# Hybrid mixer and hierarchical MoE on one Trainium2 core: g_ffn multiplies moved to ScalarE, squares in PSUM, h scaled in another order, table loads moved, operand buffers re-laid

## Chip, cores and metric

The kernel runs on one core of a Trainium2 chip. The metric is the device time of one execution in microseconds (us), the median over runs.

## What is computed

One decoder layer for 256 tokens of 1024 channels: a mixer with two branches (an RG-LRU recurrence and a causal convolution of width 31), then a mixture of 32 experts, of which each token takes two of one group, and a last RMS norm. Everything is float32. Cut to what matters here:

```python
def token_mixer(u, ...):
    z = u @ w_in                                    # 1024 x 6144
    u_rnn, u_gelu, c_val, c_gate, z_ga, z_gb = jnp.split(z, SPLITS, axis=-1)
    h = rg_lru(causal_depthwise_conv(u_rnn, ...), ...)
    y_a = (h * jax.nn.gelu(u_gelu)) @ w_rnn_out
    c = causal_depthwise_conv(c_val * jax.nn.sigmoid(c_gate), ...)
    y_b = jax.nn.silu(layer_norm(c, ...)) @ w_conf_out
    mixed = jax.nn.sigmoid(z_ga) * y_a + jax.nn.sigmoid(z_gb) * y_b
    return mixed @ w_out

def hierarchical_moe(u, w_group_router, ..., w_expert_router, ..., w_gate, w_up, w_down):
    g_logits = t @ w_group_router + b_group_router        # softmax, top 1 of 4
    e_logits = t @ w_expert_router + b_expert_router      # in the group: softmax, top 2 of 8
    for e in range(32):
        hid = silu(t @ w_gate[e]) * (t @ w_up[e])
        out = out + combine[:, e:e+1] * (hid @ w_down[e])

h = h + token_mixer(rms_norm(h, g_mix), ...)
h = h + hierarchical_moe(rms_norm(h, g_ffn), ...)
return rms_norm(h, g_final)
```

## The kernel before

Each of the five engines has its own queue, written out by hand, with semaphores between them; no scheduler changes the order. The engines are PE (TensorE), DVE (VectorE), ACT (ScalarE), POOL (GpSimd) and SP, which issues nearly all DMAs.

**The mixer.** Channels lie on the partitions in KC = 8 chunks of 128, with the T = 256 tokens along the free axis. The weights come in panels of 1 MB (128 x 2048). Each panel and each activation is split into a rounded high part (ACT: `weight_hi`, line 754; `bufA_r`, line 908) and a low part (POOL line 701, or DVE `weight_lo`, line 1019; `operand_lo`, line 1025), and `split_products` (lines 1516 to 1518) multiplies high by high, high by low and low by high: 24 matmuls of 256 columns for a chunk of 128 output channels. There are nine matrix products of 8 chunks. Six have `u_hi` and `u_lo` as moving operands (15.9 to 152.6 us). Then follow `w_rnn_out` (`bufA_r` and `bufG_r`, to 176.6), `w_conf_out` (`cpad_r` and `bufC_r`, to 199.4) and `w_out` (`bufA_r` and `gateA_r`, 199.4 to 232.0 us).

**The place of the change.** In the product with `w_out`, PE writes chunk c to PSUM bank 4 + c % 2 (`pe_wout`). DVE adds it to the residual `xT` (line 1211, `dve_h`), ACT squares the sum (line 918, `act_ssq`) and DVE adds the squares up in `lnw` (line 1209, `dve_sq`). Behind chunk c, from c = 2 on, PE computes the router's logits of chunk c - 2 (`logits`, line 1621), with the router's weights `wrt` as the other operand. They have to be multiplied by `g_ffn` first:

```python
                if c == 0:
                    v.wait_ge(router_in, 64)
                    for k in range(KC):
                        v.tensor_scalar(wrt[:, k, :], wrt[:, k, :], par[:, k, R_GFFN:R_GFFN + 1], None, ALU.mult
                                        ).then_inc(dve_gw, 1)
```

PE waits for `dve_gw` behind chunk 2. PE also waits for `dve_h` of chunk c - 2 before it writes the bank again. POOL computes the low parts of the last two panels of `w_out` at that time.

**Router and first gather.** After the last chunk PE copies h to token-major form in PSUM (line 1664, `pe_h_in`), and ACT scales it into `hn` (line 925, `act_scaled`), of which PE takes the tokens of each expert's slots by matmuls with the 0/1 matrix `sel` (line 1725). `hn` has its columns sorted by channel modulo 8, as the experts' weights lie in memory; the helper `by_stride` writes them so. Meanwhile DVE chooses groups and experts (lines 1230 to 1306) and fills `sel`. ACT computes two exponentials for the combine weights (lines 930 and 932). Then it copies the gathered tokens into `xslot` with a scale (line 943, `act_xslot`), which PE needs both for the banks of further gathers and for the gate products.

**The experts.** In five groups, with gate and up products (line 1764), down products (line 1824) and scatter (line 1697). Their weights, 96 MB, pass through a ring of 22 places of 1 MB, which SP refills when PE has freed a place. The first refills wait for `pe_gate_part` and `pe_gu_half`, the halves of the first gate product.

**Memory.** `MIXER` lists the mixer's buffers; each is allocated twice at the same address, as float32 and as its rounded form (`_r`). When the mixer is done its memory goes to the experts' buffers (`ring_high`, `ring_gain`, `hn`, `ring_out`, `xslot` and more), and `gap` puts `ring_gain` exactly on `bufD`.

## Time and profile before

| | |
|---|---|
| Median of 3 runs | 457.35 us (456.43 to 457.84) |
| The profiled execution: its time, its span | 453.75 us, 451.1 us |
| Busy share of the span: PE, DVE, ACT, POOL | 94%, 54%, 45%, 35% |
| The chain that ended last, by engine | PE 71%, DVE 9%, DMA 8%, ACT 4% |
| DMA | 143.03 MB, 317 GB/s on average |
| Mean granted clock of PE | 0.976 of full speed |

The profile is of one execution. The span runs from the first to the last instruction; the execution's own time has 2.65 us more around it. A busy share is an average over stages that have different limits. The chain is followed back from the last instruction through what released each one. A granted clock of 1.00 is 2.4 GHz, 0.50 is 1.2 GHz. The two numbers at the start of a timeline row are start and duration in us; several instructions of a kind are merged in one row with their count, and in brackets stand the idle time ahead of it and who ended it. All times are on the clock of the span.

### The profile page before, as it was taken

How to read it: one execution, taken by the hardware profiler on the slowest of the kernel's cores; microseconds unless marked ns; L12 is line 12 of the kernel's file. 1: busy time of each engine (PE TensorE's matmuls, PEld its weight loads, DVE VectorE, ACT ScalarE, POOL GpSimd, SP SyncE). 2: the span in 40 equal slices, each digit the busy share in tenths (PEclk: the TensorE clock that was granted, in tenths of full speed). 3: DMA queues.
4: the chain of work that ended last, by engine and by line, in shares of the span. 5: the costliest groups of instructions: out<-in, count | busy, mean ns of one | idle time of the engine just before them, and what ended most of it. 6: DMA issues, size and time to landing. Idle time of an engine off the chain costs nothing.

```text
span 451.1 us, 9387 instructions
## 1 busy us (share of the span) xinstructions
PE 421.9 (94%) x3722; PEld 346.2 (77%) x3722; DVE 245.5 (54%) x535; ACT 202.9 (45%) x335; POOL 156.2 (35%) x97
## 2 busy tenths in 40 slices
PE   8999999999999999995998899988969999999992
PEld 8899999998999999995997646643636576666751
DVE  3989999999999967879246411211101211211115
ACT  7764556849986498443128123220303132132013
POOL 4399998885999686008000000000000000000001
PEclk9999999999999999998899999998969999999997
DMA  8997888861765688959476999999999999999972
GB/s 295 280 282 251 291 298 287 292 200 63 203 192 182 223 317 280 369 186 399 187 295 271 357 424 418 417 425 411 421 421 421 422 419 421 421 421 418 419 290 94
DMA packets 58770, 143.03 MB, mean 317 GB/s; under 512 B 5044, under 2 KB 43964, under 8 KB 47976
## 3 DMA queue, kind: packets, MB, share of 16 engines
q1 hardware_dynamic: 58712, 142.44, 83.3%
q8 instruction: 29, 0.48, 0.4%
q14 instruction: 13, 0.11, 0.1%
q10 hardware_dynamic: 16, 0.00, 0.0%
HBM read 141.39 MB, written 1.05 MB: 316 GB/s over the span
## 4 chain that ended last, share of the span: by engine, by line
PE 71%; DVE 9%; DMA 8%; ACT 4%; SPq 4%; issue 2%; POOL 1%; POOLq 0%; ACTq 0%; DVEq 0%
PE ps L1764 14%; PE ps L1516 12%; PE ps L1518 12%; PE ps L1517 12%; PE ps L1725 8%; PE ps L1824 6%; DMA ring<-in_w_up 4%; PE ps L1697 3%; DVE wrt L1215 2%; PE ps L1467 2%; DMA ring<-in_w_in 2%; DMA ring<-in_w_rnn_out 1%; ACT xslot L943 1%; POOL ring_r L701 1%; SPq L537 1%
## 5 line engine op out<-in xcount | busy, mean ns | idle before, releaser
L701 POOL TENSOR_TENSOR ring_r<-ring,ring_r 128x1024 fp32r<-128x1024 f32 x58 | 147.4, 2577 | 49.8 <-ACT ring_r L754 49.4
L1516 PE MATMUL ps<-u_hi,ring_r 128*128 128x256 f32 x368 | 102.3, 278 | 1.0 <-ACT bufC L842 0.5
L1518 PE MATMUL ps<-u_hi,ring_r 128*128 128x256 f32 x368 | 101.7, 276 | 0.0
L1517 PE MATMUL ps<-u_lo,ring_r 128*128 128x256 f32 x368 | 101.7, 276 | 0.0
L1113 DVE SCALAR_TENSOR_TENSOR ps<-cpad,par,ps 128x256 f32<-128x256 f32 x232 | 92.0, 481 | 1.1 <-ACT ps L787 1.1
L707 POOL TENSOR_TENSOR hres<-xslot,ring 128x512 f32<-128x512 f32 x1 | 1.3, 1265 | 233.0 <-ACT xslot L1001 233.0
L1516 PEld LDWEIGHTS ps<-u_hi,ring_r 128*128 128x128 f32 x368 | 69.1, 188 | 1.9 <-ACT bufC L842 0.9
L754 ACT ACTIVATE ring_r<-ring 128x2048 fp32r<-128x2048 f32 x34 | 65.2, 1919 | 10.2 <-DMA ring<-in_w_in 5.7
L1517 PEld LDWEIGHTS ps<-u_lo,ring_r 128*128 128x128 f32 x368 | 69.2, 188 | 0.0
L1518 PEld LDWEIGHTS ps<-u_hi,ring_r 128*128 128x128 f32 x368 | 69.1, 188 | 0.0
L1381 DVE SCALAR_TENSOR_TENSOR y_lo<-ps,wslot,y_hi 128x1024 fp32r<-128x1024 f32 x9 | 11.6, 1284 | 72.6 <-ACT y_hi L939 72.6
L1396 DVE TENSOR_REDUCE wslot<-ps 32x1 f32<-32x2 f32 (+1 forms) x32 | 5.0, 156 | 74.5 <-PE ps L1780 73.8
L943 ACT ACTIVATE xslot<-ps,gcol 128x128 f32<-128x128 f32 x80 | 23.9, 366 | 47.3 <-PE ps L1725 47.3
L1764 PE MATMUL ps<-ring,xslot 128*32 128x256 f32 (+1 forms) x512 | 39.3, 392 | 4.8 <-DMA ring<-in_w_up 4.8
L1725 PEld LDWEIGHTS ps<-sel,hn 128*128 128x128 f32 x320 | 37.2, 191 | 7.5 <-issue 6.3
L1725 PE MATMUL ps<-sel,hn 128*128 128x128 f32 x320 | 40.3, 281 | 0.8 <-ACT xslot L943 0.7
L965 ACT ACTIVATE sgate<-ps 128x256 f32<-128x256 f32 x10 | 3.8, 384 | 79.9 <-PE ps L1764 79.9
L1764 PEld LDWEIGHTS ps<-ring,xslot 128*32 128x32 f32 (+1 forms) x512 | 23.7, 121 | 19.1 <-DMA ring<-in_w_up 5.7
L1516 PE MATMUL ps<-bufA_r,ring_r 128*128 128x256 f32 x128 | 37.5, 293 | 0.0
L1518 PE MATMUL ps<-bufA_r,ring_r 128*128 128x256 f32 x128 | 36.7, 286 | 0.0
L1824 PE MATMUL ps<-ring,hidT 128*32 128x512 f32 (+1 forms) x176 | 33.6, 598 | 0.9 <-ACT xslot L943 0.9
L1764 PE MATMUL ps<-ring_high,xslot 128*32 128x256 f32 (+1 forms) x320 | 25.1, 380 | 0.0
(287 smaller groups left out, 719.5 us busy)
## 6 DMA issues: line engine op xcount, KB each, us to landing
ring<-in_w_in SPq DMA_DIRECT2D x22, 1024.0 KB, 5.3
ring<-in_w_gate SPq DMA_DIRECT2D x16, 1024.0 KB, 12.8
ring_high<-in_w_gate SPq DMA_DIRECT2D x16, 1024.0 KB, 23.2
ring<-in_w_up SPq DMA_DIRECT2D x16, 1024.0 KB, 16.7
ring<-in_w_down SPq DMA_DIRECT2D x12, 1024.0 KB, 18.7
ring<-in_w_down SPq DMA_DIRECT2D x20, 512.0 KB, 13.0
extra<-in_w_up SPq DMA_DIRECT2D x8, 1024.0 KB, 25.7
ring<-in_w_rnn_out SPq DMA_DIRECT2D x4, 1024.0 KB, 5.0
```

Of the source, the lines that this page charges most:

```text
L701: gp.tensor_tensor(ring_r[:, MIX_SLOT + k % SEG, cols], ring[:, MIX_SLOT + k % SEG, cols], ring_r[:, HI_SLOT + k % SEG, cols].bitcast(F32) ...
L754: act.activation(ring_r[:, HI_SLOT + k % SEG, :], ring[:, MIX_SLOT + k % SEG, :], ACT.Copy).then_inc(act_whi, 1)
L943: return act.activation(xslot[:, chunk, :], gathered, ACT.Copy, scale=gcol[:, chunk:chunk + 1])
L1113: v.scalar_tensor_tensor(out=cpad[:, c, CONVW - 1:] if k == CONVW - 1 else conv_acc(i, j), in0=cpad[:, c, k:k + T], scalar=par[:, c, R_CCW ...
L1381: v.scalar_tensor_tensor(out=y_lo[:, :], in0=ps[:, 6:8, :].rearrange("p a b -> p (a b)"), scalar=wslot[:, pair:pair + 1], in1=y_hi[:, :].b ...
L1516: pe.matmul(dst, w_hi(k), x_hi(k), start=(k == 0), stop=False)
L1517: pe.matmul(dst, w_hi(k), x_lo(k), start=False, stop=False)
L1518: last = pe.matmul(dst, w_lo(k), x_hi(k), start=False, stop=(k == KC - 1))
L1697: last = pe.matmul(ps[:, 2 * tc + nn, :], selT[:, pair, tc * P:(tc + 1) * P], y[:, nn * 512:(nn + 1) * 512], start=False, stop=stop, skip_ ...
L1725: last = pe.matmul(dst, hn[:, tc, c * P:(c + 1) * P], sel[:, tc, pair * P:(pair + 1) * P].bitcast(F32), start=(tc == 0), stop=(tc == TC - 1))
L1764: last = pe.matmul(ps[width * j:width * (j + 1), 4, part * FE:(part + 1) * FE], xslot[:, k, j * width:(j + 1) * width], w[j][:, k, :], sta ...
L1824: last = pe.matmul(ps[width * j:width * (j + 1), 6 + nn, :], hidT[:, f, width * j:width * (j + 1)], w[j][:, at + nn * 512:at + (nn + 1) * ...
```

## The change

Five edits, with the queues of PE, POOL and SP left in their order:

1. The eight multiplies of `wrt` by `g_ffn` go from DVE (behind its addition for chunk 0) to ACT, behind its copies of chunks 2 and 3 of `bufA_r`; `dve_gw` becomes `act_gw`.
2. ACT writes the squares of chunks 1 to 6 to PSUM banks 0 and 1 (helper `squares`) and no longer to `lnw`.
3. `hn` is written in the order in which it lies, and PSUM is read with a step of 8 elements; before, PSUM was read in order and `hn` written with a step of 128 elements.
4. ACT loads the table for Exp behind the square root, through a one-element activation (`ready`), takes the first exponential ahead of the scalings of h, and loads the table for Silu ahead of the first copies into `xslot`. DVE's subtraction for the second exponential moves ahead of its wait for `pe_rank`.
5. `cpad` gets 9216 bytes for 9152, `gateA` and `bufA` change places, and the rounded views have no padding. All buffers of the mixer then start at multiples of 1024 bytes from `bufB`, and `GAP` grows by 16 words to keep `ring_gain` on `bufD`.

```diff
-GAP = 24
+GAP = 40
...
-        MIXER = [("bufB", 0), ("bufG", 0), ("cpad", CONVW - 1), ("bufC", 0), ("bufD", 0), ("gateB", 0),
-                 ("bufA", RNNW), ("gateA", 0)]
+        MIXER = [("bufB", 0, KC * T), ("bufG", 0, KC * T), ("cpad", CONVW - 1, (KC + 1) * T), ("bufC", 0, KC * T),
+                 ("bufD", 0, KC * T), ("gateB", 0, KC * T), ("gateA", 0, KC * T), ("bufA", RNNW, KC * (T + RNNW))]
+
+        def padded(t, pad):
+            return t[:, 0:KC * (T + pad)].rearrange("p (k t) -> p k t", k=KC)
...
-        def by_stride(row):
-            return row.rearrange("p (k a) -> p a k", k=KC)
+        def squares(c):
+            return ps[:, c % 2, 0:T] if 0 < c < KC - 1 else lnw[:, c // (KC - 1), :]
...
+                if p == 1:
+                    act.wait_ge(router_in, 64)
+                    for k in range(KC):
+                        act.activation(wrt[:, k, :], wrt[:, k, :], ACT.Copy, scale=par[:, k, R_GFFN:R_GFFN + 1]
+                                       ).then_inc(act_gw, 1)
             weight_hi(K_WOUT + 2)
...
-                act.activation(lnw[:, 1 + c % 2 if c else 0, :], xT[:, c, :], ACT.Square).then_inc(act_ssq, 1)
+                act.activation(squares(c), xT[:, c, :], ACT.Square).then_inc(act_ssq, 1)
             act.wait_ge(dve_var, 1)
             act.activation(stat[:, 4:6], stat[:, 2:4], ACT.Sqrt).then_inc(act_std, 1)
+            ready(ACT.Exp, 2)
+            act.wait_ge(dve_route, 1)
+            act.activation(rt[:, 1, :, 0:NG], rt[:, 0, :, 0:NG], ACT.Exp).then_inc(act_rexp, 1)
             act.wait_ge(dve_rstd2, 1)
             for half in range(2):
                 for tc in range(TC):
                     act.wait_ge(pe_h_in, TC * half + tc + 1)
-                    act.activation(by_stride(hn[:, tc, :])[:, half * P // 2:(half + 1) * P // 2, :],
-                                   ps[:, 2 * tc + half, :].rearrange("p (a k) -> p a k", k=KC), ACT.Copy,
+                    act.activation(hn[:, tc, :].rearrange("p (k a) -> p k a", k=KC)[:, :, half * P // 2:(half + 1) * P // 2],
+                                   ps[:, 2 * tc + half, :].rearrange("p (a k) -> p k a", k=KC), ACT.Copy,
                                    scale=stat[:, 6 + tc:7 + tc]).then_inc(act_scaled, 1)
 
-            act.wait_ge(dve_route, 1)
-            act.activation(rt[:, 1, :, 0:NG], rt[:, 0, :, 0:NG], ACT.Exp).then_inc(act_rexp, 1)
...
             with loop(ENG.Activation, 0, count) as r:
+                ready(ACT.Silu, 1)
...
-                    v.tensor_tensor(lnw[:, 0, :], lnw[:, 0, :], lnw[:, 1 + (c - 1) % 2, :], ALU.add).then_inc(dve_sq, 1)
+                    v.tensor_tensor(lnw[:, 0, :], lnw[:, 0, :], squares(c - 1), ALU.add).then_inc(dve_sq, 1)
                 v.wait_ge(pe_wout, c + 1)
                 v.tensor_tensor(xT[:, c, :], xT[:, c, :], ps[:, 4 + c % 2, 0:T], ALU.add).then_inc(dve_h, 1)
-                if c == 0:
-                    v.wait_ge(router_in, 64)
-                    for k in range(KC):
-                        v.tensor_scalar(wrt[:, k, :], wrt[:, k, :], par[:, k, R_GFFN:R_GFFN + 1], None, ALU.mult
-                                        ).then_inc(dve_gw, 1)
...
+            v.wait_ge(dve_step, side)
+            v.tensor_tensor(stat[:, 8:10], stat[:, 10:12], stat[:, 14:16], ALU.subtract).then_inc(dve_route, 1)
+
             v.wait_ge(dve_mask, TC)
...
-            v.wait_ge(dve_step, side)
-            v.tensor_tensor(stat[:, 8:10], stat[:, 10:12], stat[:, 14:16], ALU.subtract).then_inc(dve_route, 1)
...
-                    pe.wait_ge(dve_gw, KC)
+                    pe.wait_ge(act_gw, KC)
...
-            square_sum(1 + (KC - 1) % 2, False).then_inc(pe_ssq, 1)
+            square_sum(1, False).then_inc(pe_ssq, 1)
```

The queue of ACT around the end of the mixer before, from its copies of chunks 2 and 3 on (ring_r<-ring is `weight_hi`, bufA_r<-gateA the copy of an operand chunk; the line numbers are those of the version at hand):

```order
132 L908 ACTIVATE bufA_r<-gateA 128x256 [waits dve_yb] x2
133 L754 ACTIVATE ring_r<-ring 128x2048 [waits mixw_full0]
134 L908 ACTIVATE bufA_r<-gateA 128x256 [waits dve_yb] x2
135 L754 ACTIVATE ring_r<-ring 128x2048 [waits mixw_full1]
136 L908 ACTIVATE bufA_r<-gateA 128x256 [waits dve_yb] x2
```

The same place of ACT's queue after the change:

```order
132 L908 ACTIVATE bufA_r<-gateA 128x256 [waits dve_yb] x2
133 L912 ACTIVATE wrt<-wrt,par 128x36 [waits router_in]
134 L912 ACTIVATE wrt<-wrt,par 128x36 x7
135 L754 ACTIVATE ring_r<-ring 128x2048 [waits mixw_full0]
136 L908 ACTIVATE bufA_r<-gateA 128x256 [waits dve_yb] x2
137 L754 ACTIVATE ring_r<-ring 128x2048 [waits mixw_full1]
138 L908 ACTIVATE bufA_r<-gateA 128x256 [waits dve_yb] x2
```

The eight multiplies stand ahead of the rounding of the first panel of `w_out` (133 before, 135 after). In DVE's queue they stood between the additions of chunks 0 and 1, here before (hres<-hres,ps is line 1211, lnw<-lnw the sum of squares):

```order
120 L1211 TENSOR_TENSOR hres<-hres,ps 128x256 [waits pe_wout,dve_raw]
121 L1215 TENSOR_SCALAR wrt<-wrt,par 128x36 [waits router_in]
122 L1215 TENSOR_SCALAR wrt<-wrt,par 128x36 x7
123 L1211 TENSOR_TENSOR hres<-hres,ps 128x256 [waits pe_wout]
124 L1209 TENSOR_TENSOR lnw<-lnw 128x256 [waits act_ssq]
```

And DVE after:

```order
120 L1218 TENSOR_TENSOR hres<-hres,ps 128x256 [waits pe_wout,dve_raw]
121 L1218 TENSOR_TENSOR hres<-hres,ps 128x256 [waits pe_wout]
122 L1216 TENSOR_TENSOR lnw<-lnw,ps 128x256 [waits act_ssq]
123 L1218 TENSOR_TENSOR hres<-hres,ps 128x256 [waits pe_wout]
```

The two additions now follow each other, and the sum of squares has one operand in PSUM. The third place is ACT's queue from the square root of the norm to the first copies into `xslot`, before:

```order
143 L920 ACTIVATE stat<-stat 128x2 [waits dve_var]
144 L925 ACTIVATE hn<-ps,stat 128x64x8 [waits pe_h_in,dve_rstd2]
145 L925 ACTIVATE hn<-ps,stat 128x64x8 [waits pe_h_in] x3
146 L930 ACT_TABLE_LOAD
147 L930 ACTIVATE rt<-rt 128x2x4 [waits dve_route]
148 L932 ACTIVATE stat<-stat 128x2 [waits dve_route]
149 L947 UNCONDITIONAL_BRANCH [waits gffn_in]
150 L947 BRANCH_PREFETCH_HINT
151 L947 ISA
152 L943 ACT_TABLE_LOAD
153 L943 ACTIVATE xslot<-ps,gcol 128x128 [waits pe_gather]
```

And after:

```order
147 L925 ACTIVATE stat<-stat 128x2 [waits dve_var]
148 L715 ACT_TABLE_LOAD
149 L715 ACTIVATE stat<-ones 128x1
150 L928 ACTIVATE rt<-rt 128x2x4 [waits dve_route]
151 L933 ACTIVATE hn<-ps,stat 128x8x64 [waits pe_h_in,dve_rstd2]
152 L933 ACTIVATE hn<-ps,stat 128x8x64 [waits pe_h_in] x3
153 L938 ACTIVATE stat<-stat 128x2 [waits dve_route]
154 L953 UNCONDITIONAL_BRANCH [waits gffn_in]
155 L953 BRANCH_PREFETCH_HINT
156 L715 ACT_TABLE_LOAD
157 L715 ACTIVATE stat<-ones 128x1
```

The load for Exp has moved ahead of the scalings of h (148 after, 146 before), the load in the loop's head is the one for Silu (156), and the load that stood ahead of line 965 before is gone.

## Rows read from the trace of the kernel before

**Rows 1.** The page, part 4: the chain, shares of the span by line.

```profile
PE ps L1764 14%; PE ps L1516 12%; PE ps L1518 12%; PE ps L1517 12%; PE ps L1725 8%; PE ps L1824 6%; DMA ring<-in_w_up 4%; PE ps L1697 3%; DVE wrt L1215 2%; PE ps L1467 2%; DMA ring<-in_w_in 2%; DMA ring<-in_w_rnn_out 1%; ACT xslot L943 1%; POOL ring_r L701 1%; SPq L537 1%
```

**Rows 2.** Waits of PE, 200 to 450 us: us in total, times, longest.

```profile
PE ps L1621 <- DVE wrt L1215: 5.3, 1, 5.3
PE ps L1764 <- DMA ring<-in_w_up: 4.8, 2, 3.0
```

**Rows 3.** Timeline of DVE: start, us, what, count [idle before].

```profile
203.50 0.41 DVE L1211 TENSOR_TENSOR hres<-hres,ps 128x256 f32<-128x256 f32 x1
203.83 9.59 DVE L1215 TENSOR_SCALAR wrt<-wrt,par 128x36 f32<-128x36 f32 x8
```

**Rows 4.** Line 1215: durations in ns, least, median, greatest.

```profile
L1215 DVE TENSOR_SCALAR wrt<-wrt,par x8: 229/1140/2437, 203.8 to 213.2; 128x36 f32<-128x36 f32 x8
```

**Rows 5.** Timeline of POOL.

```profile
202.81 9.98 POOL L701 TENSOR_TENSOR ring_r<-ring,ring_r 128x1024 fp32r<-128x1024 f32 x4 [26.56 <-ACT ring_r L754]
```

**Rows 6.** Timeline of PE at the first logits.

```profile
213.47 1.07 PE L1621 MATMUL ps<-wrt,hres 128*128 128x36 f32 x4 [5.32 <-DVE wrt L1215]
```

**Rows 7.** PE by stretch: us, busy (x), granted clock, DMA, GB/s.

```profile
208.20:213.40 5.20, 0.00 (x0) 0.76 1.01 421
213.40:217.60 4.20, 4.13 (x19) 0.50 0.07 27
```

**Rows 8.** The chain: later logits (first and last of four).

```profile
218.93 0.37 PE ps L1621 x4
...
228.87 0.37 PE ps L1621 x4
```

**Rows 9.** Timeline of ACT, last products of the mixer.

```profile
189.43 1.90 ACT L754 ACTIVATE ring_r<-ring 128x2048 fp32r<-128x2048 f32 x1
193.00 0.42 ACT L908 ACTIVATE bufA_r<-gateA 128x256 fp32r<-128x256 f32 x1 [1.67 <-DVE gateA L1198]
...
207.86 0.40 ACT L918 ACTIVATE lnw<-hres 128x256 f32<-128x256 f32 x1
```

**Rows 10.** Timeline of ACT, router and first gather.

```profile
234.11 0.20 ACT L920 ACTIVATE stat<-stat 128x2 f32<-128x2 f32 x1 [1.00 <-DVE stat L1219]
...
239.32 1.28 ACT L930 ACT_TABLE_LOAD   x1
240.62 0.21 ACT L930 ACTIVATE rt<-rt 128x8 f32<-128x8 f32 x1
...
240.94 1.28 ACT L943 ACT_TABLE_LOAD   x1
242.24 1.14 ACT L943 ACTIVATE xslot<-ps,gcol 128x128 f32<-128x128 f32 x4
```

**Rows 11.** Timeline of PE, router and first gather.

```profile
234.19 3.82 PE L1664 MATMUL ps<-ident,hres 128*128 128x128 f32 x32
...
240.15 2.05 PE L1725 MATMUL ps<-sel,hn 128*128 128x128 f32 x16
242.91 2.05 PE L1725 MATMUL ps<-sel,hn 128*128 128x128 f32 x16 [0.71 <-ACT xslot L943]
```

**Rows 12.** ACT by line (busy us, mean ns); timeline at the end.

```profile
L925 ACT ACTIVATE hn<-ps,stat 128x512 f32<-128x512 f32 x4 | 3.9, 1129 | 1.1 <-PE ps L1664 1.1
...
444.91 0.69 ACT L1001 ACTIVATE xslot<-ps,stat 128x512 f32<-128x512 f32 x1 [0.23 <-DVE stat L1454]
```

**Rows 13.** PE by stretch, columns as in rows 7.

```profile
40.00:60.00 20.00, 20.00 (x179) 1.00 0.90 316
...
146.00:152.00 6.00, 6.00 (x53) 1.00 0.57 178
...
178.00:198.00 20.00, 20.00 (x171) 1.00 0.89 311
```

**Rows 14.** All engines by stretch; last two columns: DMA share, GB/s.

```profile
244.00:248.00 4.00, 4.00 (x67) 3.88 (x69) 0.81 (x5) 2.54 (x5) 0.00 (x0) 1.00 0.06 20
...
256.00:260.00 4.00, 3.16 (x34) 2.33 (x34) 1.47 (x4) 1.40 (x6) 0.00 (x0) 1.00 1.01 428
```

More of the change, by code:

```diff
@@ L219, in build @@
         u_lo = sb("u_lo", [P, KC, T], F32R, mixer_mem)
-        MIXER = [("bufB", 0), ("bufG", 0), ("cpad", CONVW - 1), ("bufC", 0), ("bufD", 0), ("gateB", 0),
-                 ("bufA", RNNW), ("gateA", 0)]
+        MIXER = [("bufB", 0, KC * T), ("bufG", 0, KC * T), ("cpad", CONVW - 1, (KC + 1) * T), ("bufC", 0, KC * T),
+                 ("bufD", 0, KC * T), ("gateB", 0, KC * T), ("gateA", 0, KC * T), ("bufA", RNNW, KC * (T + RNNW))]
+        def padded(t, pad):
+            return t[:, 0:KC * (T + pad)].rearrange("p (k t) -> p k t", k=KC)
         with ExitStack() as alias:
-            bufB, bufG, cpad, bufC, bufD, gateB, bufA, gateA = (
-                sb(name, [P, KC, T + pad], F32, alias) for name, pad in MIXER)
-        def packed(t):
-            return t.rearrange("p k t -> p (k t)")[:, 0:KC * T].rearrange("p (k t) -> p k t", t=T)
-        _, bufG_r, cpad_r, bufC_r, _, _, bufA_r, gateA_r = (
-            packed(sb(name + "_r", [P, KC, T + pad], F32R, mixer_mem)) for name, pad in MIXER)
+            bufB, bufG, cpad, bufC, bufD, gateB, gateA, bufA = (
+                padded(sb(name, [P, words], F32, alias), pad) for name, pad, words in MIXER)
+        _, bufG_r, cpad_r, bufC_r, _, _, gateA_r, bufA_r = (
+            padded(sb(name + "_r", [P, words], F32R, mixer_mem), 0) for name, _, words in MIXER)
         vecs = bufB[0:NROW, 0:4, :].rearrange("p a b -> p (a b)")
@@ L336, in build @@
         dve_h = sem("dve_h")
-        dve_gw = sem("dve_gw")
+        act_gw = sem("act_gw")
         pe_logit = sem("pe_logit")
```

## The prediction

> **What bounds the kernel now.** I read the page first. TensorE (PE) is busy for 94% of the span (its part 1, in the table above), and lines of PE make up most of the chain that ended last; the one VectorE (DVE) group that stands out in it is `wrt` of line 1215 with 2% [rows 1]. So time is to be won only where PE itself stands still, or where it runs slowly.
>
> The waits of PE from 200 us on come next [rows 2]. The longest is the wait of the logits (line 1621) for the eight multiplies `wrt *= g_ffn` of line 1215: 5.3 us in one piece. PE waits for DMA 4.8 us in the experts, and 0.7 us for ScalarE (ACT), which fills `xslot`.
>
> Then the place itself. DVE starts the eight multiplies at 203.83 and is through at 213.42 [rows 3]. They have 36 columns each, and take between 229 and 2437 ns [rows 4]: the same instruction is once ten times as long as another time. POOL's four subtractions stand at 202.81 to 212.79, 2.5 us each [rows 5]. The reader is to see that DVE's long ones end when POOL's do: while POOL works, one multiply of DVE passes for one subtraction of POOL, and the last ones at 229 ns come when POOL is through. The addition of line 1211 at 203.50, which has one operand in PSUM, takes 0.41 us for 256 columns while POOL works [rows 3], so it isn't held.
>
> The Trainium skill (SBUF — State Buffer, "SBUF: two separate sides") says that VectorE and GpSimd lock a shared pair of ports for a whole instruction, and that a VectorE operation takes part in it when it is in a two-port mode or has two inputs in SBUF. By that the multiplies are held, as the rows show, and so would be the additions `lnw += lnw` of line 1209, which stand behind them in the queue, but not with one of the inputs in PSUM. The sum doesn't rest on it.
>
> Last, what the stall does to PE's clock: it is granted 0.76 on average over the idle stretch and 0.50, which is 1.2 GHz, for 4.2 us behind it, against 1.00 in stretches where PE runs through [rows 7, 13]. So the stall costs more than its 5.3 us.
>
> **The multiplies on ACT: 7.4 us.** PE stops at 213.47 - 5.32 = 208.15 [rows 6] and reaches the logits of the next chunk at 218.93: 10.78 us for one step of the loop over c. Undisturbed, the same step takes (228.87 - 218.93) / 3 = 3.31 us [rows 8]. The stall and the slow clock behind it together are 10.78 - 3.31 = 7.47 us; I take 7.4. All of it goes if `act_gw` is there before 208.15, and if nothing else is late.
>
> ACT issues the multiplies behind its copies of chunks 2 and 3, at 189.5. Bounds for the eight: below, the 0.20 us of the smallest ACT operations less their overlap, about 0.15 x 8 = 1.2 us; above, the four 128x128 copies with a scale from SBUF, 1.14 us for four [rows 10], so 2.3 us for eight. I take 1.7 us. Queued behind them stands `weight_hi(K_WOUT)` (1.90 us), and behind that the copy at 193.00, ahead of which ACT stood idle for 1.67 us [rows 9]. That idle time covers them: at 1.7 us the copy is late by nothing, at 2.3 us by 0.6 us, and DVE's consumer of that copy comes only after the next chunk of PE. Without this cover the price would be 1.7 us. POOL has no work then, and `router_in` was asked for with the panels of `z_gb`, long before. The semaphore is there at about 191.3, 17 us ahead of PE.
>
> What is late next? DVE can take the addition of chunk 1 when PE's chunk 1 is through, 24 x 0.118 us ahead of 208.15, at 205.3. The sums of squares then come while POOL still works (to 212.79). With their second operand in PSUM they are of the form of line 1211, 0.41 us. ACT squares chunk 0 at 207.86, as before [rows 9], and chunk 1 behind it; sum and `dve_h` of chunk 2 follow by about 209.5, and PE wants `dve_h` of chunk 2 for its chunk 4 at 208.15 + 3.31 = 211.5. PE wants POOL's last half at about 218.3 + 1.5, and POOL is through at 212.79. So nothing takes the stall's place. The other six squares in PSUM are worth nothing by themselves: ACT and DVE wait for PE there.
>
> **Table loads and the gather: 0.7 us.** Before, ACT scales h until 239.31, loads the table for Exp (1.28 us, to 240.60), computes two exponentials, loads another (240.94 to 242.22) and only then fills `xslot` [rows 10]. PE's first four chunks of the gather run 240.15 to 242.20, and it waits 0.71 us for the bank [rows 11]. Afterwards, on the clock of the trace before: the Exp table loads 234.31 to 235.60, behind the Sqrt; the warming activation and the first Exp end at about 236.0; the scalings of h start there and not at 239.32 - 3.9 = 235.4 [rows 10, 12]. PE makes their inputs in four steps to 238.01 [rows 11]. One scaling takes 1.13 us, and starts (3.9 - 1.13) / 3 = 0.92 us after the one before [rows 12]; a 512-wide ACT operation on a plain layout takes 0.69 us [rows 12]. The new form writes in order and reads PSUM with a step of 8 elements, which no row shows. Bounds: 0.69, then PE's last input decides and the scalings end at 238.9; 1.13, then 236.0 + 3 x 0.92 + 1.13 = 239.9. Both are ahead of 240.15, when PE begins the gather for DVE's `sel`, so the faster form is worth nothing and the later start costs nothing; I take 1.1, the nearer row. The second Exp follows at 240.1, the load for Silu ends at 241.4, its warming activation at 241.6. The first copy into `xslot` starts at 241.6 and not at 242.24, and the first pair (0.6 us) is done at 242.2, as PE ends its fourth chunk. The 0.7 us wait goes. What hid the load for Silu before, the gate products, isn't needed any more.
>
> The rows show 239.32 + 1.28 = 240.60 and the Exp at 240.62: nothing more than the load. The Trainium skill (ScalarE: Activation LUTs, "What ACT_TABLE_LOAD costs") puts a switch at 1.28 us and a drain of 1.38 us. By that, a load put ahead of the scalings would push their end to about 241.3, and the gain of 0.7 would turn into a loss of 1.1; the trace has no such gap.
>
> The subtraction that moves ahead of DVE's wait for `pe_rank` is 0.15 us long and falls into the gap in which DVE waits for PE; 0 to 0.1 us, taken as nothing.
>
> **Operand layout: 0.2 us.** The rounded operands of the last three matrix products now lie at multiples of 1024 bytes from each other. Matmuls per window, less two that reach in: 177 in 20 us is 113.0 ns for `u_hi`/`u_lo` at 40 us, 51 in 6 us is 117.6 ns at 146 us, and 169 in 20 us is 118.3 ns for `cpad_r`/`bufC_r` [rows 13]. The second of these has the same operands as the first, and those already lie 8192 bytes apart. So the pace of 118 doesn't need a skewed operand; it came at about 144 us and stayed. Bounds for the 576 matmuls of the three products: nothing, and 576 x 5.3 ns = 3.1 us if the layout restores 113.0. Nearest is the pace with straight operands in this part of the program: 0.7 ns less on 384 matmuls, 0.3 us. I take 0.2.
>
> **Does it reach the end?** The experts' weights come at full rate from 256 us on; at 244 to 248 us the DMA share is 0.06 [rows 14]. So the stream starts with what PE frees after the first gate product, and that is earlier by all of the gain. From there the same loads and the same work follow. The sum: 7.4 + 0.7 + 0.2 = 8.3 us.
>
> The profiled execution took 453.75 us, with a span of 451.1 us; the median is 457.35 us, 3.6 us above it. I take the gain from both: a span of 442.8 us, a profiled time of 445.4 us, and a median of 457.35 - 8.3 = 449.05 us.
>
> **Rivals.** (1) The layout is the cause of the slow pace: 3.1 us and not 0.2, 446.1 us. For it: the three products with skewed operands all run at 118 ns. Against it: `u_hi` at 146 us. The pace could also come out otherwise after a restart. 20%. (2) Part is given back in the experts: PE waits there for DMA for 4.8 us and more, and if the stream didn't move with PE, the gain would be short of that: 8.3 - 4.8 = 3.5 us, 453.85 us. Against it: the idle DMA at 244 us. 8%. (3) The multiplies on ACT are held by something and `act_gw` is late, or a wait for POOL's halves takes the stall's place: the change doesn't do what it says, 457.0 us. Against it: 17 us of margin. 4%. (4) The other side: the scaling reads PSUM with a long step and is slow. Beyond 1.2 us each, every microsecond more costs four, since PE waits for all four. At 2.26 us (twice 1.13) the gain is 4 us; from 3.3 us each it is gone, and at 3.6 us each the kernel takes 458.5 us. No row is nearer than 1.13. 3%. My forecast has 65%.
>
> **How the numbers follow.** Of the forecast's own range, 448.0 to 450.3, most is the spread of medians (456.43 to 457.84 before). With rival 1 and most of rival 2 the range is 445.3 to 452.8 us. A change of 0.3% (1.4 us) is about what can be told from none: faster 0.92, same 0.04, slower 0.04.
>
> **What would show it.** Right: no wait of PE at line 1621; granted clock 1.00 throughout 200 to 240 us; eight `wrt` operations on ACT near 189.5 us in under 2.3 us; chunk steps of 3.3 us from the first on; DVE's sums of squares near 0.42 us while POOL works; no wait of line 1725 for `xslot`; the matmul count of the last product unchanged within 1%. Wrong: a PE wait for `act_gw`, `hn` or POOL, more DMA waits in the experts than 8 us, or 113 ns in the last three products.

## The result and the profile after

| | before | after |
|---|---|---|
| Median (5 runs each) | 457.35 us (454.32 to 459.5) | 444.76 us (442.92 to 447.74) |
| Ratio, 95% interval | | 0.9733 [0.9671, 0.9795] |
| The profiled execution: time, span | 453.75, 451.1 us | 442.92, 440.1 us |
| Mean granted clock of PE | 0.976 | 0.984 |

The change is 12.6 us faster by the medians and 11.0 us by the spans. Forecast were 8.3 us and a median of 449.0; the median measured lies 0.5 us below the range of 445.3 to 452.8. What happened lies between the forecast and rival 1: the operand layout was worth 2.4 us in this trace and 1.5 us in a second one of the same kernel, where 0.2 was forecast and rival 1 had 3.1.

Executions of one kernel spread by some 5 us: timed again, the changed kernel had a median of 446.33 us (0.9741 [0.9697, 0.9786]), 11.8 us less by the ratio. That the first median lies 0.5 us outside the range is within that scatter; that the layout's term was too small is not.

First the stall. The longest waits of PE from 200 us on, after the change (us in total, times, longest), to be held against [rows 2]:

```profile
PE ps L1767 <- DMA ring<-in_w_up: 4.8, 2, 3.0
PE ps L1793 <- DVE hid L1403: 2.4, 6, 1.3
PE ps L1767 <- DMA ring_out<-in_w_up: 1.9, 1, 1.9
PE ps L1767 <- DMA ring_gain<-in_w_up: 1.6, 1, 1.6
```

The wait for `wrt`, 5.3 us before, is gone, and so is the one for `xslot` ahead of the second half of the gather. The waits for DMA in the experts are nearly what they were: 4.8 + 1.9 + 1.6 = 8.3 us, and 8.1 us before (4.8, 1.9 and 1.4 for the same three). ACT at the place to which the multiplies moved (start, us, what, count [idle before]); compare [rows 9]:

```profile
188.27 1.82 ACT L912 ACTIVATE wrt<-wrt,par 128x36 f32<-128x36 f32 x8
190.00 1.91 ACT L754 ACTIVATE ring_r<-ring 128x2048 fp32r<-128x2048 f32 x1
191.85 0.42 ACT L908 ACTIVATE bufA_r<-gateA 128x256 fp32r<-128x256 f32 x1
```

The eight take 1.82 us, `weight_hi` follows at once, and the copy at 191.85, ahead of which 1.67 us were idle before, has no idle time any more. The idle time that was to cover the multiplies is used up, and no new wait of PE shows. DVE's sums of squares, and POOL at the same time:

```profile
206.99 0.42 DVE L1216 TENSOR_TENSOR lnw<-lnw,ps 128x256 f32<-128x256 f32 x1 [3.21 <-ACT ps L923]
...
208.20 0.42 DVE L1216 TENSOR_TENSOR lnw<-lnw,ps 128x256 f32<-128x256 f32 x1 [0.45 <-ACT ps L923]
```

```profile
201.14 10.09 POOL L701 TENSOR_TENSOR ring_r<-ring,ring_r 128x1024 fp32r<-128x1024 f32 x4 [25.14 <-ACT ring_r L754]
```

With one operand in PSUM they take 0.42 us while POOL works until 211.23. PE's logits in the chain, which mark the steps of the loop over c; compare [rows 8]:

```profile
206.04 0.37 PE ps L1624 x4
...
209.22 0.37 PE ps L1624 x4
...
212.40 0.37 PE ps L1624 x4
```

The step is 3.18 us from the first on. Before it was 10.78 us and then 3.31. That even the undisturbed steps are shorter by 0.13 us is the first sign of the layout. From here on, "pace" is the time from the start of one chunk of 24 matmuls to the start of the next. PE by stretch (us, busy (x matmuls), granted clock, DMA share, GB/s), to be read against [rows 7, 13]:

```profile
40.00:60.00 20.00, 20.00 (x179) 1.00 0.90 317
146.00:152.00 6.00, 6.00 (x56) 1.00 0.55 178
178.00:198.00 20.00, 20.00 (x179) 1.00 0.86 307
206.20:218.90 12.70, 12.70 (x114) 1.00 1.02 413
```

The clock stays at 1.00 where it had been at 0.50. And the matmul count of `w_conf_out` (178 to 198 us) is 179 in 20 us, the same as that of `u_hi` at 40 us, where it was 171. ACT at the router:

```profile
224.07 1.28 ACT L715 ACT_TABLE_LOAD   x1
225.36 0.20 ACT L715 ACTIVATE stat<-ones 128x1 f32<-128x1 f32 x1
225.47 0.19 ACT L928 ACTIVATE rt<-rt 128x8 f32<-128x8 f32 x1
225.57 2.00 ACT L933 ACTIVATE hn<-ps,stat 128x512 f32<-128x512 f32 x3
227.78 0.69 ACT L933 ACTIVATE hn<-ps,stat 128x512 f32<-128x512 f32 x1 [0.21 <-PE ps L1667]
...
228.81 1.28 ACT L715 ACT_TABLE_LOAD   x1
...
231.08 0.62 ACT L949 ACTIVATE xslot<-ps,gcol 128x128 f32<-128x128 f32 x2 [0.78 <-PE ps L1728]
```

Both table loads stand where nothing waits for them: the one for Silu is over at 230.09, and ACT then waits 0.78 us for PE. PE's gather runs in one piece, against the two pieces in [rows 11]:

```profile
229.89 3.93 PE L1728 MATMUL ps<-sel,hn 128*128 128x128 f32 x32
233.74 1.59 PE L1767 MATMUL ps<-ring,xslot 128*32 128x256 f32 x24
```

**Where the 11.0 us are**, by PE's start of each stage before and after:

| Stretch | before | after | gain, us |
|---|---|---|---|
| to the start of `w_rnn_out` | 152.60 | 152.22 | 0.38 |
| to the start of `w_out` | 199.39 | 197.72 | 1.29 |
| chunks 0 and 1 of `w_out` | to 205.12 | to 203.16 | 0.29 |
| chunks 2 and 3 (stall, slow clock) | 14.01 us | 6.26 us | 7.75 |
| chunks 4 to 7, norm and router, to the gather | to 240.15 | to 229.89 | 0.55 |
| gather, to the first gate product | 4.75 us | 3.85 us | 0.90 |
| from there to the end | 206.20 us | 206.36 us | -0.16 |

The stall's row holds some of the pace as well. With edit 1 alone, where the stall is gone and the layout is the old one, chunks 2 and 3 take 6.57 us (starts at 206.07 and 212.64). So the stall is 14.01 - 6.57 = 7.44 us, and 6.57 - 6.26 = 0.31 us is pace. Together: 7.44 us are the multiplies, 0.90 the gather, 1.29 + 0.29 + 0.31 + 0.55 = 2.44 us the last three products, whose operands edit 5 moved, and 0.38 us lie ahead of them, in products whose operands it left in place; with -0.16 that is 11.0.

The last row is less firm than it looks. The same code from the first gate product to the end took between 205.3 and 209.2 us in the eighteen traces of this case (206.20 in a second one of the kernel before, 208.12 in a second one of the changed kernel), so a tenth of a microsecond there says nothing.

### The profile page after: what moved, and what is told of

It reads as the page before. It is cut to its first block, busy times and chain, and to the rows that moved or that the text cites. A ratio compares the mean times of both kernels' runs of the same rounds, so it can differ in the third digit from the quotient of the medians.

```text
span 440.1 us, 9389 instructions
## 1 busy us (share of the span) xinstructions
PE 416.6 (95%) x3722; PEld 341.2 (78%) x3722; DVE 236.5 (54%) x527; ACT 202.0 (46%) x344; POOL 156.4 (36%) x97
## 4 chain that ended last, share of the span: by engine, by line
PE 51%; DVE 35%; DMA 4%; ACT 4%; SPq 2%; issue 2%; POOLq 0%; POOL 0%; ACTq 0%; DVEq 0%
DVE ps L1120 21%; PE ps L1767 14%; PE ps L1728 8%; PE ps L1827 6%; PE ps L1519 5%; PE ps L1520 5%; PE ps L1521 5%; DMA ring<-in_w_up 4%; PE ps L1700 3%; PE ps L1470 3%; DVE ps L1133 1%; ACT xslot L949 1%; SPq L537 1%; DVE cpad L1179 1%; DVE ps L1168 1%
## 5 line engine op out<-in xcount | busy, mean ns | idle before, releaser
L1519 PE MATMUL ps<-bufA_r,ring_r 128*128 128x256 f32 x128 | 36.0, 281 | 0.0
L1521 PE MATMUL ps<-bufA_r,ring_r 128*128 128x256 f32 x128 | 35.3, 276 | 0.0
```

Source lines behind the costliest of these rows:

```text
L1519: pe.matmul(dst, w_hi(k), x_hi(k), start=(k == 0), stop=False)
L1521: last = pe.matmul(dst, w_lo(k), x_hi(k), start=False, stop=(k == KC - 1))
```

## The experiments: which edit gives what

**Edit 1 alone.** Before, with the block of edit 1 from the diff above:

```diff
+                if p == 1:
+                    act.wait_ge(router_in, 64)
+                    for k in range(KC):
+                        act.activation(wrt[:, k, :], wrt[:, k, :], ACT.Copy, scale=...).then_inc(act_gw, 1)
...
-                    pe.wait_ge(dve_gw, KC)
+                    pe.wait_ge(act_gw, KC)
```

> The kernel before with the multiplies of wrt on ACT alone (edit 1). By my step: no wait of PE at the logits, granted clock 1.00, 7.4 us less: about 450 us against 457 (ratio 0.984), span near 444. If the sums of squares with both inputs in SBUF are held by POOL now, up to 2 us of it is lost and PE waits ahead of chunk 4; the run with the squares back in lnw showed them held for 2.2 us without a wait of PE, so I expect no loss.

Measured: 0.9827 [0.9794, 0.986], which is 7.9 us; span 444.0, 7.1 us less. The wait at the logits is gone, and the stall's stretch is 7.44 us shorter. The sums of squares, still with both operands in SBUF, are held by POOL, and PE doesn't wait for them. The gather still has its wait:

```profile
236.44 2.05 PE L1725 MATMUL ps<-sel,hn 128*128 128x128 f32 x16 [0.69 <-ACT xslot L948]
```

So edit 1 carries its forecast of 7.4 us without help from the others.

**All but the layout** (edits 1 to 4).

```diff
-GAP = 40
+GAP = 24
...
-        MIXER = [("bufB", 0, KC * T), ...
+        MIXER = [("bufB", 0), ("bufG", 0), ("cpad", CONVW - 1), ...
```

> The changed kernel with the old buffer layout (edits 1 to 4 without 5). Theory A: the last three products run at 118 to 120 ns; the span is 440.1 + 3.3 = about 443.4 us, which is the 8.1 us that edits 1 to 4 were forecast to give, and the pause at the router's weights stays away. Theory B: 113 ns all the same, span near 440 us.

Measured: 0.9817 [0.9765, 0.9869], 8.4 us (6.0 to 10.8), where 8.1 were forecast for edits 1 to 4. The last products keep the old pace (columns as above):

```profile
178.00:198.00 20.00, 20.00 (x171) 1.00 0.80 286
```

Against the whole change (0.9733) this is 0.8% more, 3.8 us, but with the two intervals anything from 0 to 1.6% is possible. The ratios alone don't settle the layout; the paces below do. The profiled span is 446.0 us, 2.6 over the expectation. It is 5.9 us above the changed kernel's: 1.7 us lie ahead of `w_rnn_out`, where `u_hi` ran slower though the layout leaves it alone, 2.6 us between there and the gather, and 1.6 us in the experts.

**All but the squares in PSUM** (edit 2 undone).

```diff
-                act.activation(squares(c), xT[:, c, :], ACT.Square).then_inc(act_ssq, 1)
+                act.activation(lnw[:, 1 + c % 2 if c else 0, :], xT[:, c, :], ACT.Square).then_inc(act_ssq, 1)
```

> The changed kernel with the squares of h in lnw again (edit 2 undone). If two inputs in SBUF make DVE's sums wait for POOL: the sums at about 207 to 210 us take up to 2.4 us instead of 0.42, dve_h of chunk 2 comes late, and PE waits 0.5 to 2.5 us ahead of chunk 4; the span is that much over 440.1. Rival (POOL is through by then or the sums have enough slack): no wait of PE, time within 0.3% of the changed kernel's.

Measured: 0.9727 [0.9662, 0.9792], as the whole change. DVE's sums, then POOL:

```profile
208.62 2.19 DVE L1216 TENSOR_TENSOR lnw<-lnw 128x256 f32<-128x256 f32 x1 [2.98 <-ACT lnw L923]
210.74 0.41 DVE L1218 TENSOR_TENSOR hres<-hres,ps 128x256 f32<-128x256 f32 x1
211.63 1.73 DVE L1216 TENSOR_TENSOR lnw<-lnw 128x256 f32<-128x256 f32 x1 [0.48 <-ACT lnw L923]
...
214.17 0.42 DVE L1216 TENSOR_TENSOR lnw<-lnw 128x256 f32<-128x256 f32 x1 [0.49 <-ACT lnw L923]
```

```profile
202.78 10.29 POOL L701 TENSOR_TENSOR ring_r<-ring,ring_r 128x1024 fp32r<-128x1024 f32 x4 [26.43 <-ACT ring_r L754]
```

The same sum takes 2.19 us with both inputs in SBUF while POOL works, 0.42 when POOL is through (at 213.07), and 0.42 with one input in PSUM while POOL works. So the sums are held, but two sums held for 1.8 and 1.3 us fit into a step of 3.2 us. By itself edit 2 is worth nothing that can be measured.

**All but the order of the scaling** (edit 3 undone).

```diff
-                    act.activation(hn[...].rearrange("p (k a) -> p k a", k=KC)[:, :, half * P // 2:(half + 1) * P // 2],
-                                   ps[:, 2 * tc + half, :].rearrange("p (a k) -> p k a", k=KC), ACT.Copy,
+                    act.activation(hn[...].rearrange("p (k a) -> p a k", k=KC)[:, half * P // 2:(half + 1) * P // 2, :],
+                                   ps[:, 2 * tc + half, :].rearrange("p (a k) -> p a k", k=KC), ACT.Copy,
```

> The changed kernel with the old form of the scaling of h (hn written with a step, PSUM read in order; edit 3 undone). By my step the scalings take 1.13 us again and end about 229.7 on the changed kernel's clock, just ahead of PE's gather at 229.9: no wait of PE, or 0.1 us; time within 0.3% of the changed kernel's. Rival: the scalings end too late and PE waits up to 0.5 us for hn or xslot.

Measured: 0.972 [0.9674, 0.9766]. ACT and PE:

```profile
227.22 3.85 ACT L933 ACTIVATE hn<-ps,stat 128x512 f32<-128x512 f32 x4
```

```profile
231.54 3.93 PE L1728 MATMUL ps<-sel,hn 128*128 128x128 f32 x32
```

Slower scalings (1.13 us each, as before), and the gather still runs in one piece.

**All but the table loads** (edit 4's loads and the early Exp undone):

```diff
-            ready(ACT.Exp, 2)
-            act.wait_ge(dve_route, 1)
-            act.activation(rt[:, 1, :, 0:NG], rt[:, 0, :, 0:NG], ACT.Exp).then_inc(act_rexp, 1)
...
-                ready(ACT.Silu, 1)
```

> The changed kernel with ACT's exponentials and table loads as before (edit 4 without the subtraction on DVE undone). By my step: PE waits for ACT again in the first gather, but since the scalings of h now end 0.4 us earlier (0.69 us instead of 1.13 for the last one), by 0.3 to 0.7 us only; 0.5 us on the span. Rival (the gather's wait is hidden by something else): no wait of line 1728.

Measured: 0.976 [0.9704, 0.9817]. PE's gather:

```profile
231.39 4.23 PE L1726 MATMUL ps<-sel,hn 128*128 128x128 f32 x32
```

It is 0.3 us longer than with edit 4, where 0.7 us of wait stood before. So edit 4 alone takes the whole wait away (as the run before this one shows), edit 3 alone some 0.4 us of it, and the two are not added.

**The layout alone** (before, with edit 5).

```diff
-GAP = 24
+GAP = 40
...
+        MIXER = [("bufB", 0, KC * T), ("bufG", 0, KC * T), ("cpad", CONVW - 1, (KC + 1) * T), ...
```

> The kernel before with the new buffer layout alone (edit 5). Theory A: the products from 144 us on run at 113.3 ns, 2.72 us per chunk and not 2.83 to 2.88; the span falls by about 27 chunks x 0.13 = 3.5 us, less what the stall at the router's weights swallows (the part of the gain ahead of it, about 2.5 us, is lost if POOL and DVE's multiplies don't start earlier). Theory B: the pace stays at 118 ns, or changes without regard to the layout; time within 0.3% of before.

Measured: 0.9997 [0.997, 1.0024], nothing. But the matmuls are faster. PE by stretch, then its wait at the logits, then POOL:

```profile
178.00:198.00 20.00, 20.00 (x179) 1.00 0.88 311
```

```profile
212.15 1.07 PE L1621 MATMUL ps<-wrt,hres 128*128 128x36 f32 x4 [5.76 <-DVE wrt L1215]
```

```profile
201.49 9.97 POOL L701 TENSOR_TENSOR ring_r<-ring,ring_r 128x1024 fp32r<-128x1024 f32 x4 [25.15 <-ACT ring_r L754]
```

PE comes to the logits at 206.39 and not at 208.15, 1.76 us earlier, and waits 5.76 us for 5.32. The end of the stall is POOL's matter, and POOL started only 1.32 us earlier (201.49 for 202.81). So 0.44 us of PE's head start went into a wait that another engine ends. The first gate product still came 2.1 us earlier (242.79 for 244.90); of that, 1.1 remained in the span, as PE waited for DMA 0.8 us more in the experts, a stage that takes 205.3 to 209.2 us in these traces whatever was changed. The time of 12 runs (0 us, at most some 1.4 to either side) is nevertheless less than the 2.1 us, and why isn't shown.

**All but the multiplies** (edit 1 undone): they go back to DVE behind its addition for chunk 0.

```diff
+                if c == 0:
+                    v.wait_ge(router_in, 64)
+                    for k in range(KC):
+                        v.tensor_scalar(wrt[:, k, :], wrt[:, k, :], ..., ALU.mult).then_inc(dve_gw, 1)
```

> The changed kernel with the eight multiplies of wrt back on DVE behind the addition of chunk 0 (edits 2 to 5 without 1). If the port is held by POOL: PE waits 5 to 7 us at the first logits again, the granted clock falls to 0.5 behind it, and the span is 7 to 9 us longer than 440.1 us. Rival (the stall was not what cost the time): within 2 us of 440.1.

Measured: 0.9952 [0.9917, 0.9986], span 451.5, which is 11.4 us above 440.1 where 7 to 9 were expected; 8.5 us of it are the stall, 1.2 lie ahead of `w_rnn_out` and 1.8 in the experts. PE's wait, and its clock over it and behind it:

```profile
212.93 1.06 PE L1624 MATMUL ps<-wrt,hres 128*128 128x36 f32 x4 [5.76 <-DVE wrt L1217]
```

```profile
208.00:214.00 6.00, 1.07 (x5) 0.79 0.87 362
214.00:218.50 4.50, 4.50 (x23) 0.53 0.00 0
```

Chunks 2 and 3 take 9.52 + 5.29 us against 3.08 + 3.18 in the whole change: here the stall costs 8.55 us, where it was 7.44 with the old layout. In the other trace that has the new layout and the stall (the layout alone) they take 9.52 + 4.56, which makes it 7.82, so this difference isn't firmly one of the layout. By time, edit 1 on top of the other four is worth 2.2% (1.5 to 2.9) and alone 1.7% (1.4 to 2.1). Whether edits 1 and 5 help each other stays open.

**The two kernels once more**, unchanged, since the pace looked partly like luck.

> The kernel before, unchanged, profiled a second time. The question is whether the slow matmul pace from about 144 us on (117.6 ns instead of 113.3 ns between matmuls of 256 columns, for u_hi/u_lo too) is a property of the program or of one execution. Theory A (the layout of the operands makes it): 118 ns or more again in the last three products, chunk steps of 2.83 us and more. Theory B (the pace is a matter of luck when PE starts again after a pause): the pace may be 113 ns here, with 2.72 us per chunk, or change at another place.

> The changed kernel, unchanged, profiled and timed a second time. If the choice between 2.72 and 2.83 us per chunk is luck at PE's restarts: 2.72 at some other set of stretches than the first profile's, which had 2.72 everywhere (440.1 us); span between 440 and 444. If the first profile's paces are a property of the program: 2.72 everywhere again.

Measured for the one before: 455.55 us in one run, span 453.0. Its `u_hi` products, which ran at 2.72 in the first trace from 106 to 139 us, ran at 2.83 there. And behind 144 us, where the forecast had found them slow, they ran at 2.72, while `w_conf_out` stayed at 2.85 and `w_out` at 2.88:

```profile
110.00:130.00 20.00, 20.00 (x172) 1.00 0.59 167
146.00:152.00 6.00, 6.00 (x55) 1.00 0.35 112
...
178.00:198.00 20.00, 20.00 (x171) 1.00 0.79 284
```

The changed kernel again: 0.9741 [0.9697, 0.9786], span of the profile 445.2 against 440.1, above the 440 to 444 expected. Its windows:

```profile
40.00:60.00 20.00, 20.00 (x179) 1.00 0.90 314
...
110.00:130.00 20.00, 20.00 (x172) 1.00 0.59 167
...
178.00:198.00 20.00, 20.00 (x172) 1.00 0.80 287
```

It fell to 2.83 at the pause of PE before 106 us and kept that into `w_out`. At this pace the last three products and the router took 1.5 us less than with the old layout, not 2.4. So at the changed kernel's layout there are two paces, 2.72 and 2.83, and in all traces read they changed only at a break in the run of these matmuls: a pause of PE, the passage from one product to the next, or the logits in between. My reason for 0.2 us in the forecast was that I had seen `u_hi` at the second pace.

## The experiments: what in the layout sets the pace

Five of the first six kernels are the whole change with one line that moves buffers; the other is edits 1 to 4 with the old layout, moved. Each `shift` is a buffer that nobody uses, ahead of `u_hi` (so all moving operands move against the weights `ring_r`), or in one case ahead of `ring_r` as well (so nothing moves against anything).

```diff
+        sb("shift", [P, 16])          # 16 words: 64 bytes
         u_hi = sb("u_hi", [P, KC, T], F32R, mixer_mem)
```

> The changed kernel with 64 bytes put ahead of u_hi, so that every buffer of the mixer and of the experts lies 64 bytes further on; the distances between them stay multiples of 1024 bytes. Theory R (the distance between the operands decides): the products from 152 us on reach 2.72 us per chunk again. Theory S (the start address itself decides): they stay at 2.83 us or more, and so may the first six products.

> The changed kernel with 64 bytes put at the very start of memory, so that the weights' ring moves with the operands. The run that moved the operands alone ran at 2.88 us per chunk in all nine products. Theory W (what counts is the operand's start relative to the weights', modulo 128 bytes): the paces of the changed kernel come back, 2.72 or 2.83 us per chunk. Theory S (the operand's own start modulo 128 counts): 2.88 us in all nine.

> The changed kernel with 128 bytes ahead of u_hi. If the place modulo 128 bytes decides: 2.72 or 2.83 us per chunk, never 2.88. If any move of the operands against the weights costs (the distance of 64 was not special): 2.88 in all nine again.

> Edits 1 to 4 with the old layout, and 64 bytes ahead of u_hi. Then u_hi, u_lo, bufG and cpad lie where 64 bytes more made the pace 2.88, and bufC, bufA and gateA lie at the place modulo 128 that the new layout gives them, though their distances are no multiples of 1024 (the two operands of w_out are 8320 bytes apart). Theory M128 (place modulo 128): the six first products at 2.88 us per chunk, those with w_rnn_out and w_conf_out between (one operand of each kind, 2.83 to 2.91), w_out at 2.72 or 2.83. Theory R1024 (distance a multiple of 1024): w_out at 2.85 or more, the first six at 2.72 or 2.83.

> The changed kernel with 32 bytes ahead of u_hi: the operands lie 96 bytes (modulo 128) from the weights and not 64. If only the equal place (0 modulo 128) costs: 2.72 or 2.83 us per chunk as in the changed kernel, time within 0.3% of it. If 64 is the one good place: 2.8 to 2.9 everywhere, span 444 to 448. If it avoids the slower of the two paces: 2.72 everywhere, 1 to 2 us less than the changed kernel's median.

> The changed kernel with 96 bytes ahead of u_hi: the operands lie 32 bytes (modulo 128) from the weights. The same three cases as with 32 bytes more; if the order hi, lo matters, this one differs from that one.

In one more kernel the distances between the two operands of each of the last three products are no multiples of 1024 bytes any more (128 bytes over one for `w_rnn_out`, 256 for `w_conf_out`, 512 for `w_out`), but all stay multiples of 128:

```diff
-        MIXER = [... ("bufC", 0, KC * T), ("gateA", 0, KC * T), ("bufA", RNNW, ...)]
+        MIXER = [... ("skewC", 0, 64), ("bufC", 0, KC * T), ("skewG", 0, 96), ("gateA", 0, KC * T), ("skewA", 0, 128), ("bufA", RNNW, ...)]
```

> The changed kernel with dummy words between the buffers, so that the two moving operands lie at a multiple of 1024 bytes plus 128 in the product with w_rnn_out, plus 256 with w_conf_out, plus 512 with w_out. Theory R1024 (only multiples of 1024 are fast): all three at 2.83 to 2.9 us per chunk. Theory R128 (multiples of 128 are enough; before, the distances were off by 64, 64 and 128, so this is already doubtful): all three at 2.72. If 512 or 256 is enough, only the products with smaller remainders are slow. If the pace is luck alone: no relation.

PE by stretch with 64 bytes ahead of `u_hi`:

```profile
40.00:60.00 20.00, 20.00 (x169) 1.00 0.82 285
...
178.00:198.00 20.00, 20.00 (x169) 1.00 0.87 306
```

With 64 bytes ahead of everything:

```profile
40.00:60.00 20.00, 20.00 (x179) 1.00 0.89 313
...
178.00:198.00 20.00, 20.00 (x172) 1.00 0.88 313
```

The old layout, moved by 64 bytes:

```profile
40.00:60.00 20.00, 20.00 (x169) 1.00 0.83 288
...
178.00:198.00 20.00, 20.00 (x172) 1.00 0.88 313
```

The distances that are no multiples of 1024, here `w_conf_out` with 256 bytes:

```profile
178.00:198.00 20.00, 20.00 (x178) 1.00 0.81 284
```

With 32 bytes ahead of `u_hi`:

```profile
40.00:60.00 20.00, 20.00 (x171) 1.00 0.85 296
178.00:198.00 20.00, 20.00 (x171) 1.00 0.85 297
```

A count of 179, 172, 171 or 169 in 20 us is 2.72, 2.83, 2.84 to 2.85 or 2.88 us a chunk, with the two matmuls that reach in taken off. All kernels together, with the place of the two moving operands (high, low) against `ring_r`, modulo 128 bytes. The places are worked out from the sizes in the order of allocation; the traces hold no addresses. The paces are those before the first logits:

| Kernel | `u` | `w_rnn_out` | `w_conf_out` | `w_out` | span, time |
|---|---|---|---|---|---|
| before, e2, e3 | 64, 64: 2.72 or 2.83 | 0, 64: 2.83 or 2.91 | 64, 0: 2.85 | 0, 0: 2.88 | |
| after, two profiles | 64, 64: 2.72 or 2.83 | 64, 64: 2.72 or 2.83 | same | same | 440.1 and 445.2; medians 444.76, 446.33 |
| +64 before `u_hi` | 0, 0: 2.88 | 0, 0: 2.88 | 0, 0: 2.88 | 0, 0: 2.88 | 448.5; 451.56 (1 run) |
| +64 before all | 64, 64: 2.72 | 64, 64: 2.83 | 2.83 | 2.83 | 443.4; 445.89 (1 run) |
| +128 before `u_hi` | 64, 64: 2.72 | 64, 64: 2.83 | 2.83 | 2.83 | 441.4; 444.21 (1 run) |
| old layout, +64 | 0, 0: 2.88 | 64, 0: 2.83 | 0, 64: 2.83 | 64, 64: 2.83 | 447.1; 449.78 (1 run) |
| +32 before `u_hi` | 96: 2.84 | 96: 2.84 | 96: 2.84 | 96: 2.84 | 449.7; 0.985 [0.9818, 0.9882] |
| +96 before `u_hi` | 32: 2.83, then 2.80 | 32: 2.80 | 32: 2.80 | 32: 2.80 | 444.5; 447.06 (1 run) |
| distances 128, 256, 512 modulo 1024 | 64: 2.83, then 2.72 | 64: 2.83 | 64: 2.72 | 64: 2.83 | 444.0; 446.49 (1 run) |

(In the rows with one number the two operands lie alike. "e2" is all but the layout, "e3" edit 1 alone.) What follows:

- The distance of 1024 bytes between the operands isn't what helps: 256 modulo 1024 runs at 2.72 too. Its three products ran at 2.83, 2.72 and 2.83, which fits none of the single theories put down for it, but the two paces of a good place.
- The place against the weights modulo 128 bytes does. Moving all operands by 64 bytes makes all nine products 2.88, the six with `u_hi` among them, whose operands edit 5 had not moved. Moving them by 128, or the weights with them, doesn't. The old layout moved by 64 bytes turns the paces round as foretold: `u_hi` becomes slow, `w_out` loses its 2.88.
- The place shows in the time too, in the one shift that was timed against the kernel before: with 32 bytes more the ratio is 0.985 [0.9818, 0.9882], clear of the 0.9733 [0.9671, 0.9795] of the changed kernel.
- The best pace, 2.72, has been seen only at 64 bytes. But 2.83 is seen there as well, and which of the two it is changes at the breaks told of above. What chooses stays open; no run here settles it, and why the place matters at all wasn't looked into either.

The single runs are not compared with each other by their times, which spread by 5 us for one kernel, but by the paces, which repeat within 0.01 us.

## Why the prediction was wrong, step by step

**The multiplies on ACT, 7.4 us: right.** 7.9 us by ratio and 7.1 us by span for edit 1 alone; 7.44 from chunk to chunk. The eight took 1.82 us (forecast 1.7, bounds 1.2 to 2.3), and the cover was where it had been looked for.

**What is late next: nothing, right.** The sums of squares took 0.42 us. Undone, they showed that the step left room for 2.19 us. The Trainium skill (SBUF — State Buffer, "SBUF: two separate sides") has VectorE operations with two inputs in SBUF take part in the port pair that it shares with GpSimd, and this pair of rows, 2.19 against 0.42 us for the same 256 columns, agrees.

**Table loads and gather, 0.7 us: right.** 0.90 us in the trace, and the wait gone. Two inner terms were off. The scaling took 0.69 us and not 1.1: I had put the new form at the nearer of two rows, the strided one, and it belonged with the plain one. That cost nothing, since 1.13 us each (edit 3 undone) still ended in time. And of the two edits, edit 4 does it alone. No drain followed the loads: 224.07 + 1.28 is 225.35, and the activation starts at 225.36. The Trainium skill (ScalarE: Activation LUTs, "What ACT_TABLE_LOAD costs") names one of 1.38 us; the trace doesn't have it here, and the trace decides.

**Operand layout, 0.2 us: wrong, this is the step that failed.** It was worth 2.4 us in the first trace, not far from the 3.1 of rival 1, to which I had given 20%, and 1.5 us in the second, halfway. The term was sized by one slow stretch of `u_hi` in one trace, and the second trace of the same kernel has it at the fast pace. The observation was right: `u_hi` did run at 117.6 ns at 146 us. The inference wasn't: "the pace of 118 doesn't need a skewed operand" took two things for one. 117.6 ns (2.83) is the second pace of a good place; 118.8 ns (2.85) and 120 ns (2.88) are paces of a bad one, and these lie only one to three matmuls apart in a window of 20 us. The forecast had the means to see it: chunks of `w_out` in the old layout took 2.88 us and chunks of `u_hi` at 146 us 2.83, a difference of 2% that windows of 6 us can't show and that the starts of single matmuls do. The undisturbed step of 3.31 us, which I had taken as fixed, fell to 3.18 in both traces. Two of the signs named for a wrong forecast came: 113 ns in the last three products, and, against "unchanged within 1%", 179 matmuls for 171 in `w_conf_out`.

**Does it reach the end: yes, right.** 0.16 us were given back from the first gate product on in the first trace, and 1.9 us between the second traces of the two kernels, in a stage that varies by 3.8 us by itself; the times, 11.8 and 12.2 us less by the ratios, leave no room for rival 2's loss of 4.8 us. The sign set for it, DMA waits above 8 us, was no good: they were 8.1 us before, since [rows 2] held only the first of three lines. Rivals 3 and 4 didn't happen either.

**The price of the whole.** 7.44 + 0.90 + 2.44 + 0.38 - 0.16 = 11.0 us of span. By the medians it is 12.6; the 1.6 us between are within the spread of both kernels (5 us each). The 0.38 us are luck, as edit 5 doesn't move those operands. The range's fast end, 445.3, had 0.8 us for the spread of medians under rival 1's 446.1, which is little for a spread of 5 us between runs; the median fell 0.5 us below it. With the layout at 1.5 to 2.4 us and the gather at 0.9, the forecast's sum would have been 9.8 to 10.7 us and the median 447.5 to 446.6, within the range; what lies beyond is spread.

No kernel tried beats the changed one clearly: the one without edit 3 has 443.2 us, 0.972 [0.9674, 0.9766], which is inside the interval of 0.9733.

## What to carry to other kernels

When one instruction comes with durations from 229 to 2437 ns, look at what runs on the other engines at the time; a small operation that is held is best given to an engine that isn't, in an idle gap that the profile shows. Where the same matmul runs at paces 2 or 4% apart, don't take one slow stretch as proof that the slow ones have one cause: read the starts of single matmuls, compare stretches of one place in memory, and take a second profile of the same kernel before you size a term by a pace. An edit that speeds up an engine ahead of a wait which another engine ends can lose part of its gain there (0.44 of 1.76 us here), and a later stage that varies by more than the edit can hide the rest: read such an edit by stage.

## What the hardware showed that I had not expected

- The pace of the float32 products (moving operand 128 x 256, weights 128 x 128) depends on where the moving operand lies against the weights modulo 128 bytes: 113.3 ns a matmul at best at 64, 118.3 at 96, 120.0 at 0. The Trainium skill (SBUF — State Buffer, "Who interferes with whom") says that PE and ACT never wait on anyone. Whether that holds between engines no run here tests, but the place of its own operands changed PE's pace by up to 6%. The Trainium skill (TensorE: Matmul & The Clock Gate, "Wait — 56ns, not 53.3ns?") puts a warm matmul at the columns by 2.4 GHz and some 2.5 ns, an estimate of 109.2 ns for 256; the best measured here was 113.3, and for this form that decides.
- One layout has two paces, 113.3 and 117.7 ns, between which PE changed at breaks in its run, both at a granted clock of 1.00. The span of one and the same kernel was 440.1 us in one profile and 445.2 in another; 3.3 us of the difference were there at the first gate product, most of them from the pace, and 1.8 us came in the experts.
- ACT read PSUM with a step of 32 bytes at full pace, 0.69 us for 512 elements, and wrote SBUF with a step of 512 bytes at 1.13 us. The Trainium skill (Advanced Engine Details and Errata, "SBUF Cachelines") wants at least two hits on a line of 16 bytes to hide the memory's latency; a write with a step of 512 bytes has one, and its 1.13 us agree.
